# Attention sums of squares after piece 29 of the gating stage, their scales between the third and fourth state-space split

## The chip, the cores and the metric

The kernel runs on one core of a Trainium2 chip. The metric is the device time of one execution in microseconds (us): the median of the timed runs. TensorE (PE) multiplies; its weight loads overlap the multiplies and are listed as PEld. VectorE (DVE), ScalarE (ACT) and GpSimd (POOL) do the element-wise work, SyncE (SP) issues most transfers.

## The reference

One layer of a hybrid encoder over 1088 tokens (1024 of a prompt, 64 of a running stream). The part that the change touches is the end of the layer: both branches are gated, each is normalised by its own root mean square over 1024 columns, and both go through one output projection.

```python
zs = jax.nn.gelu(y_ssm, approximate=False)
y_ssm = zs * jax.nn.sigmoid(zs @ w_glu + b_glu)        # the gating stage
y_ssm = y_ssm * jax.nn.silu(z_ssm)
y_ssm = _rmsnorm(y_ssm, ssm_ng)
...
y_att = _rmsnorm(o * jax.nn.silu(z_att), att_ng)       # o: attention output, 8 heads of 128
y = jnp.concatenate([y_ssm, y_att], axis=-1)
x = x + (y @ w_out)
```

## The kernel before, in words

All matrices are kept transposed (features on the 128 partitions, 1088 tokens along the row). Large products are made in **pieces**: `Weights.multiply` (L176) multiplies a weight tile of 256 input rows by 128 output columns with all tokens, in 18 matmuls (two row blocks, three products of a high and a low part, three column groups `COLS`). ACT makes the high part of the weight (`split_hi`, L166, instruction on L169), DVE the low part (`split_lo`, L171, on L173), each four pieces ahead of its use; SP loads the raw weight into one of four buffers as soon as the split that used it last is done (`load`, L160). Every engine walks through the program in the order in which its own block was written, and waits on counted semaphores.

The stages around the change, in order:

- The attention loop over 8 heads, 32 pieces a head. Each head's gated output `ZR` (z) is stored, squared by ACT (L1335, at step `YSQ_AT` = 29 of the next head) and added by POOL to the running sum of squares `SQA` (L1131, which raises `sqa`).
- The **gating stage** (`part(None, False, True, 7)`), 32 pieces, here called g0 to g31, in eight groups of four, with the attention of the last head woven in. After each group ACT takes the sigmoid into `SG` (L1272, trace name QR), DVE multiplies twice (`gate_glu`, L1403 and L1405), ACT squares (`square_glu`, L1235), POOL stores the group to `ys_s` (L1162) and adds the square to `SQS` (L1165, which raises `sqs`). The last head's square (L1335, at step 29) waits until seven additions to `SQS` are done, because it shares the buffer `QG` (trace name KR), and POOL's last addition to `SQA` waits for that square. The sigmoid of the last group waits until the store of the seventh group has landed (L1270).
- **Between the stages** ACT and DVE turn the eight state-space tiles into high and low parts: `split_ys` (L1252, L1256) and `rest_ys` (L1418). Tiles 0 to 6 come back from memory (`load_ys`, L1095: two of them after each of g28 to g30 has been multiplied, the seventh after g31), tile 7 follows the last gating (`gate_glu(7)`, `square_glu(7)`).
- The **output stage**, 16 chunks of 8 pieces; the pieces of the first chunk are here called c0 to c7. c0 to c3 take the attention half into the PSUM tensor `GB`, c4 to c7 the state-space half into `TB`. In the first chunk the norm scales are made on the way, once for each half (w = 1 attention, w = 0 state space): `sums(w)` (PE, 9 products of `SQA` or `SQS` with a column of ones, L1700), `scales(w)` (DVE: mean, then after ACT's `root(w)`, L1363, reciprocals, and a diagonal matrix `DG`, L1501 to L1512), `broadcast(w)` (PE, ones times diagonal, L1711 and L1713) and `spread(w)` (ACT, copies to SBUF, L1369). `SUM_AT`, `SCALE_AT`, `ROOT_AT` and `BC_AT` (L1064) give the step after which each engine issues them: for w = 1 after c0 the sums, scales and root, after c2 the broadcast; for w = 0 after c4 and c6. `split_hi`/`split_lo` of step s in this chunk are for piece s + 4, so that of c4 stands at step 0, just ahead of `root(1)` and `scales(1)`. c4 waits for its weight parts and for `spread(1)`.

Of the kernel before, what the change touches and what calls it, by code (L numbers as in the profile page):

```python
# [23 lines left out]
NH, HD = 8, 128  # L24
# [3 lines left out]
P = 128  # L28
TOK = SEQ + DEC
KT = D_MODEL // P  # L30
TT = SEQ // P + 1
# [19 lines left out]
def build_kernel(nc, x_prompt, x_sample, cache_k, cache_v, cache_logf, state_ssm_re, state_ssm_im,  # L51
# [8 lines left out]
    V, S, G, T = nc.vector, nc.scalar, nc.gpsimd, nc.tensor  # L60
# [3 lines left out]
    def sem(name):  # L64
        if name not in sems:
            sems[name] = nc.alloc_semaphore(name=f"{name}_{phase[0]}")
        return sems[name]
# [54 lines left out]
    with ctx:  # L122
# [4 lines left out]
        ones = sb("ones", [P, P])  # L127
# [7 lines left out]
        TB = ctx.enter_context(nc.psum_tensor("TB", [P, 5 * 512], f32))  # L135

        def group(bank, b, p=slice(0, P)):

            return bank[p, 512 * b:512 * b + COLS[b][1]]

        def cols(a, b):

            return a[:, COLS[b][0]:COLS[b][0] + COLS[b][1]]
# [57 lines left out]
        with ExitStack() as st:  # L201
# [42 lines left out]
            e = {n: sem("gate_" + n) for n in names}  # L244
# [6 lines left out]
            with nc.Block() as block:  # L251
# [157 lines left out]
                def _(dve):  # L409
# [109 lines left out]
                    for (src, dst), (_, low) in zip(halves(GB, fx, slice(0, NH)), halves(GB, fl)):  # L519
                        ins = V.scalar_tensor_tensor(dst, src, bf[:], low, ALU.add, ALU.add)  # L520
# [77 lines left out]
        with ExitStack() as st:  # L598
# [33 lines left out]
            e = {n: sem("ssm_" + n) for n in names}  # L632
# [360 lines left out]
        with ExitStack() as st:  # L993
# [13 lines left out]
            NR = 9  # L1007
# [3 lines left out]
            e = {n: sem("att_" + n) for n in names}  # L1011

            KG = D_SSM // P
# [5 lines left out]
            RB = (SQS, SQA)  # L1019
# [15 lines left out]
            f = {n: sem("out_" + n) for n in onames}  # L1035
# [9 lines left out]
            def raw(slot):  # L1045

                return slot.bitcast(f32)
# [13 lines left out]
            RW = TOK // REC  # L1061
            Z_AT = {26: (0, 1), 27: (2, 3), 28: (4, 5), 30: (6, 7)}
            YA_AT = {1: 0, 4: 1, 6: 2, 9: 3, 11: 4, 14: 5, 17: 6, 29: 7}
            SUM_AT, SCALE_AT, ROOT_AT, BC_AT = {0: 1, 4: 0}, {0: 1, 4: 0}, {0: 1, 4: 0}, {2: 1, 6: 0}  # L1064
            TR_AT = 2

            def keys(i):

                return (P * (i + 1), P) if i < NR - 1 else (PAST + DEC, DEC)

            def row_at(s, at):

                return ROWS[at.index(s)], at.index(s)

            with nc.Block() as block:
# [144 lines left out]
                def _(act):  # L1220
# [8 lines left out]
                    def square_glu(n):  # L1229
                        act.wait_ge(e["yg"], n + 1)  # L1230
                        if n:
                            act.wait_ge(e["sqs"], n)
                        if n == KG - 1:
                            act.wait_ge(e["sqa"], NH)
                        S.activation(QG[:], SG[:], ACT.Square).then_inc(e["sqg"], 1)  # L1235
# [13 lines left out]
                    def split_ys(k):  # L1249
                        if k < KG - 1:  # L1250
                            act.wait_ge(ysin[k], 16)
                            S.activation(YH[:, k], raw(XL[:, k]), ACT.Copy, scale=vec[:, 16 + k:17 + k]).then_inc(f["yshi"], 1)  # L1252
                        else:
                            act.wait_ge(e["yg"], KG)
                            act.wait_ge(W.mm, W.multiplied(OUT0 - 1))
                            S.activation(YH[:, k], SG[:], ACT.Copy, scale=vec[:, 16 + k:17 + k]).then_inc(f["yshi"], 1)  # L1256
# [109 lines left out]
                    def spread(w):  # L1366
                        act.wait_ge(f["bc_mm"], 2 - w)
                        for b in range(3):
                            S.copy(cols(RB[w], b), group((GB, TB)[w], b)).then_inc(f["bc"], 1)  # L1369
                    for k in range(KG - 1):  # L1370
                        split_ys(k)
                    square_glu(KG - 1)
                    split_ys(KG - 1)
# [17 lines left out]
                def _(dve):  # L1391
# [7 lines left out]
                    def gate_glu(n):  # L1399

                        dve.wait_ge(e["sig"], 2 * n + 2)
                        dve.wait_ge(e["zs_in"], 32 * (n + 1))
                        V.tensor_tensor(SG[:], SG[:], ZG[:], ALU.mult).then_inc(e["y1"], 1)  # L1403
                        dve.wait_ge(e["y1"], n + 1)
                        V.tensor_tensor(SG[:], SG[:], ZS, ALU.mult).then_inc(e["yg"], 1)  # L1405
# [10 lines left out]
                    def rest_ys(k):  # L1416
                        dve.wait_ge(f["yshi"], k + 1)
                        V.scalar_tensor_tensor(YL[:, k], raw(XL[:, k]) if k < KG - 1 else SG[:], vec[:, 16 + k:17 + k],  # L1418
                                               YH[:, k].bitcast(f32), ALU.mult, ALU.subtract).then_inc(f["yslo"], 1)
# [95 lines left out]
                    def take_att(n, b):  # L1515

                        dve.wait_ge(W.mm, W.multiplied(out_piece(n, HPC - 1)))
                        if isinstance(n, int) and n == 0:
                            dve.wait_ge(f["bc"], 3)
                        for (src, dst), (_, r) in zip(halves(GB, OT[b]), halves(GB, RB[1])):  # L1520
                            V.tensor_tensor(dst, src, r, ALU.mult).then_inc(f["ea"], 1)
# [20 lines left out]
                                        TB[:, 3 * 512:5 * 512].rearrange("p (m n) -> p m n", n=P), ALU.add).then_inc(f["add"], 1)  # L1542

                    for k in range(KG - 1):
                        rest_ys(k)
                    gate_glu(KG - 1)
                    rest_ys(KG - 1)
# [22 lines left out]
                def _(pe):  # L1570
                    W.credit("pe")

                    def part(h, gemm, att, ha):
                        for s in range(NPC):
                            if gemm:
# [9 lines left out]
                                k = PIECE * (s % 8)  # L1585
# [10 lines left out]
                                           free=free if s % GP == 0 else None)  # L1596
                            if gemm and s - 1 in RT_AT:
                                pe.wait_ge(e["rt"], 2 * h + RT_AT[s - 1] + 1)
                            if att and s in O_AT:

                                i, p = row_at(s, O_AT)
                                w, n = keys(i)
                                pe.wait_ge(e["pt_act"], NR * ha + p + 1)
                                if 4 <= i < NR - 1:
                                    pe.wait_ge(e["pt_dve"], 4 * ha + i - 3)
                                if p:
                                    pe.wait_ge(e["y"], NR * ha + p)
                                O = TB[:, 4 * 512:4 * 512 + n]
                                if i < NR - 1:
                                    for b in range(i + 1):  # L1610
                                        ins = T.matmul(O, VT[:, b], PT[:, b * P:(b + 1) * P], start=b == 0, stop=b == i)  # L1611
                                else:
                                    T.matmul(O, CV[:], PT[:, 0:DEC], start=True, stop=False)
                                    ins = T.matmul(O, VT[0:DEC, TT - 1], PT[0:DEC, P:P + DEC], start=False, stop=True)
                                ins.then_inc(e["o_mm"], 1)
                            if att and s in S_AT:
                                i, p = row_at(s, S_AT)
                                w, n = keys(i)
# [9 lines left out]
                                if i < NR - 1:  # L1628
# [4 lines left out]
                                    ins = T.matmul(TB[:, w - P:w], identb[:], maskb[:], start=False, stop=True)  # L1633
                                else:
# [4 lines left out]
                                    ins = T.matmul(TB[0:DEC, PAST:w], identb[0:DEC, 0:DEC], maskb[0:DEC, 0:DEC],  # L1639
                                                   start=False, stop=True)  # L1640
# [5 lines left out]
                            if att and s in T_AT:  # L1646
                                i, p = row_at(s, T_AT)
                                w, n = keys(i)
# [5 lines left out]
                                if i < NR - 1:  # L1654
                                    for b in range(i + 1):
                                        ins = T.transpose(TB[:, 1024 + b * P:1024 + (b + 1) * P], PR[:, b * P:(b + 1) * P], ident[:])  # L1656
                                else:
                                    stand(pe, "pe")
                                    T.transpose(TB[:, 1024:1024 + DEC], PR[0:DEC, 0:PAST], ident[0:DEC, 0:DEC])
                                    ins = T.transpose(TB[0:DEC, 1024 + P:1024 + P + DEC], PR[0:DEC, PAST:w], ident[0:DEC, 0:DEC])  # L1660
                                ins.then_inc(e["pt_mm"], 1)
                            if gemm and s in SS_AT:

                                w, p = SS_AT[s]
# [4 lines left out]
                                for c, d, n in ((0, 0, 512), (512, 512, 512), (SEQ, 4 * 512 + P, DEC)):  # L1669
                                    ins = T.matmul(TB[:, d:d + n], ones[:], SQ[:, c:c + n], start=True, stop=True)  # L1670
                                ins.then_inc(e["ss_mm"], 1)
                            if gemm and s in (KT_AT, VT_AT):
# [9 lines left out]
                                for m in range(TT):  # L1682
                                    n = min(P, TOK - m * P)
                                    d = base + m * P if m < TT - 1 else 4 * 512
                                    ins = T.transpose(TB[0:n, d:d + P], src[:, m * P:m * P + n], ident[:])  # L1685
                                ins.then_inc(e[name + "_mm"], 1)
                    part(0, True, False, None)
                    with pe.Fori(1, NH) as h:
                        part(h, True, True, h - 1)
                    part(None, False, True, NH - 1)  # L1690

                    def sums(w):
                        if w:
                            pe.wait_ge(e["sqa"], NH)
                            pe.wait_ge(e["y"], NR * NH)
                        else:
                            pe.wait_ge(e["sqs"], KG)
                        for m in range(TT):
                            n = min(P, TOK - m * P)
                            ins = T.matmul(TB[0:n, 4 * 512 + TT * w + m:4 * 512 + TT * w + m + 1], RB[w][:, m * P:m * P + n],  # L1700
                                           ones[:, 0:1], start=True, stop=True)
                        ins.then_inc(f["ss"], 1)

                    def broadcast(w):
                        pe.wait_ge(f["dg"], 2 - w)
# [91 lines left out]
```

## Time and profile before

| | us |
|---|---|
| median of 3 runs | 2391.18 (2389.49 to 2395.77) |
| profiled execution | 2393.34 |
| its span, first to last instruction | 2391.8 |
| PE busy in it | 2143.6 (90%) |
| DVE, ACT, POOL busy | 1027.2, 692.6, 442.0 |
| mean granted clock of PE, as a share of 2.4 GHz | 0.947 |

A timeline line reads: start, time covered, engine, line of the kernel, operation, output tile <- input tiles, shapes, count, and in brackets how long the engine had been idle before it and what ended that wait. Adjacent like instructions are merged. PEclk in a table of windows is the granted clock, 1.00 at 2.4 GHz and 0.50 at 1.2 GHz.

### The profile page before, as it was taken

The numbers are of one execution on the slowest core, as the hardware profiler recorded it, in microseconds if no ns is written. First come the engines' busy times: TensorE is split into PE (matmuls) and PEld (weight loads), VectorE is DVE, ScalarE is ACT, GpSimd is POOL, SyncE is SP. The second block draws the span as 40 slices with busy tenths as digits, with TensorE's granted clock in tenths as the row PEclk, the third lists the DMA queues.
The fourth block names the chain that finished last, engine by engine and source line by source line (L and its number), as shares of the span: only waits on it lengthen the run. The fifth ranks groups of instructions, "written<-read, shape, count | busy, mean of one in ns | idle before, by whom it ended". The sixth has DMA issues, their size and how long they took to land.

```text
span 2391.8 us, 36293 instructions
## 1 busy us (share of the span) xinstructions
PE 2143.6 (90%) x12932; PEld 2038.3 (85%) x12932; DVE 1027.2 (43%) x1929; ACT 692.6 (29%) x1386; POOL 442.0 (18%) x635
## 2 busy tenths in 40 slices
PE   2549788887988799999999999999998989999997
PEld 2538788887878699999999999999998878999997
DVE  4763535444453333344434343525255553323332
ACT  3312122122212223333333333333335551111110
POOL 0032542344144100010101000010102221222221
PEclk8669999898999899999999999999999999999999
DMA  4121121121112122121212112121226452332331
GB/s 125 62 63 53 37 63 40 41 58 49 53 39 59 45 47 65 34 74 33 75 31 65 43 45 62 41 66 33 73 58 234 128 168 64 86 93 79 89 87 55
DMA packets 196804, 162.48 MB, mean 68 GB/s; under 512 B 27818, under 2 KB 178508, under 8 KB 195412
## 3 DMA queue, kind: packets, MB, share of 16 engines
q1 hardware_dynamic: 177060, 101.18, 15.9%
q0 software_dynamic: 14432, 49.49, 6.8%
q10 hardware_dynamic: 5264, 11.19, 1.3%
q8 instruction: 28, 0.46, 0.1%
q14 instruction: 20, 0.16, 0.0%
HBM read 124.92 MB, written 36.88 MB: 68 GB/s over the span
## 4 chain that ended last, share of the span: by engine, by line
PE 60%; DVE 2%; DMA 1%; ACT 1%; issue 1%; POOL 0%; DVEq 0%; SPq 0%; ACTq 0%; POOLq 0%
PE GB L185 42%; PE TB L185 8%; PE TB L1611 3%; PE TB L1632 2%; PE TB L1670 1%; PE TB L1656 1%; DMA ys_s<-QR 1%; PE TB L1685 1%; PE TB L1725 1%; DMA XL<-ys_s 0%; DVE QR L1405 0%; DVE QR L1403 0%; ACT whi L169 0%; ACT L1227 0%; ACT QR L1272 0%
## 5 line engine op out<-in xcount | busy, mean ns | idle before, releaser
L185 PE MATMUL GB<-XH,whi 128*128 128x384 f32 (+1 forms) x2880 | 673.3, 342 | 88.6 <-DVE wlo L173 74.2
L173 DVE TENSOR_TENSOR wlo<-wraw,whi 128x256 fp32r<-128x256 f32 x548 | 253.7, 469 | 913.3 <-ACT whi L169 911.0
L185 PE MATMUL GB<-XL,whi 128*128 128x384 f32 (+1 forms) x2880 | 645.4, 332 | 0.0
L185 PE MATMUL GB<-XH,wlo 128*128 128x384 f32 (+1 forms) x2880 | 643.8, 332 | 0.0
L185 PEld LDWEIGHTS GB<-XH,whi 128*128 128x128 f32 x2880 | 492.7, 192 | 112.0 <-DVE wlo L173 56.3
L169 ACT CAST whi<-wraw 128x256 fp32r<-128x256 f32 x548 | 221.8, 406 | 1087.0 <-PE GB L185 896.6
L185 PEld LDWEIGHTS GB<-XL,whi 128*128 128x128 f32 x2880 | 501.5, 192 | 0.0
L185 PEld LDWEIGHTS GB<-XH,wlo 128*128 128x128 f32 x2880 | 500.4, 191 | 0.0
L1129 POOL DMA_DIRECT2D ya_s<-ZR x7 | 4.0, 578 | 755.5 <-DVE ZR L1447 755.5
L1474 DVE RECIPROCAL SQ<-SQ 128x136 f32<-128x136 f32 x128 | 127.6, 997 | 1.1
L1305 ACT ACTIVATE PR<-PR,nmx 128x128 f32<-128x128 f32 (+8 forms) x72 | 53.4, 742 | 160.5 <-DVE nmx L1460 160.5
L185 PE MATMUL TB<-XH,whi 128*128 128x384 f32 (+1 forms) x384 | 84.8, 329 | 0.0
L185 PE MATMUL TB<-XL,whi 128*128 128x384 f32 (+1 forms) x384 | 84.6, 328 | 0.0
L185 PE MATMUL TB<-XH,wlo 128*128 128x384 f32 (+1 forms) x384 | 84.6, 328 | 0.0
L1227 ACT ACT_TABLE_LOAD x64 | 82.1, 1283 | 1.1
L968 PE MATMUL TB<-U,MT 128*128 128x137 f32 x128 | 37.5, 387 | 45.8 <-DVE H L828 45.8
L1611 PE MATMUL TB<-PT,VT 128*128 128x128 f32 x576 | 74.7, 275 | 0.0
L862 POOL TENSOR_TENSOR SS<-PJ 128x512 f32<-128x512 f32 x8 | 10.3, 1293 | 344.7 <-DMA PJ<-pk_s 344.7
L1632 PE MATMUL TB<-KN,QN 128*128 128x512 f32 (+2 forms) x192 | 72.5, 486 | 0.0
L1611 PEld LDWEIGHTS TB<-PT,VT 128*128 128x128 f32 x576 | 71.5, 191 | 0.4 <-issue 0.3
L968 PEld LDWEIGHTS TB<-U,MT 128*128 128x128 f32 x128 | 30.4, 287 | 48.0 <-issue 48.0
L1458 DVE CUSTOM_DVE_ANT_0 PR<-TB,NCB 128x128 f32<-128x128 f32 (+8 forms) x72 | 51.1, 709 | 35.8 <-PE TB L1633 35.5
(375 smaller groups left out, 2375.9 us busy)
## 6 DMA issues: line engine op xcount, KB each, us to landing
wraw<-in_w_in SPq DMA_DIRECT2D x388, 128.0 KB, 2.2
wraw<-in_w_out SPq DMA_DIRECT2D x128, 128.0 KB, 2.1
xt<-in_x_prompt SPq DMA_DIRECT2D x8, 1024.0 KB, 4.8
NCB<-nc_s POOLq DMA_DIRECT2D x8, 608.0 KB, 4.9
zs_s<-U ACTq DMA_DIRECT2D x8, 544.0 KB, 3.0
zg_s<-UZ ACTq DMA_DIRECT2D x8, 544.0 KB, 2.7
XL<-zg_s SPq DMA_DIRECT2D x8, 544.0 KB, 4.7
VR<-zg_s POOLq DMA_DIRECT2D x8, 544.0 KB, 4.7
```

Of the source, the lines that this page charges most:

```text
L169: S.copy(whi[:, s % SPL], wraw[:, s % RAW]).then_inc(self.hi, 1)
L173: V.tensor_tensor(wlo[:, s % SPL], wraw[:, s % RAW], whi[:, s % SPL].bitcast(f32), ALU.subtract).then_inc(self.lo, 1)
L185: ins = T.matmul(group(GB if bank is None else bank, b), w[:, s % SPL, kk], x[:, k + kk, c:c + n], start=first and kk == 0 and i == 0, sto ...
L968: T.matmul(TB[:, c:c + SC], MT[:, g], Ug[:, g], start=True, stop=False)
L1227: o.then(S.activation(tabs[:], epsc[:], func))
L1305: S.activation(PR[0:n, 0:w], PR[0:n, 0:w], ACT.Exp, bias=nmx[0:n], accum_out=rsum[0:n]).then_inc(e["exp"], 1)
L1458: o.then(V.tensor_tensor_reduce(out=PR[0:n, 0:w], in0=TB[0:n, 0:w], in1=NCB[0:n, c:c + w], scale=1.0, scalar=-3e38, op0=ALU.add, op1=ALU.m ...
L1474: o.then(V.reciprocal(a, a))
L1611: ins = T.matmul(O, VT[:, b], PT[:, b * P:(b + 1) * P], start=b == 0, stop=b == i)
L1632: T.matmul(TB[:, c:c + cw], q, KN[:, c:c + cw], start=True, stop=c + cw < w)
L1656: ins = T.transpose(TB[:, 1024 + b * P:1024 + (b + 1) * P], PR[:, b * P:(b + 1) * P], ident[:])
L1670: ins = T.matmul(TB[:, d:d + n], ones[:], SQ[:, c:c + n], start=True, stop=True)
```

## The change

`sums(1)` is issued in the gating stage, after g29, in place of after c0. `root(1)` and `scales(1)` are issued between the split of state-space tile 2 and that of tile 3 (`ATT_SCALE_K` = 3), in place of after the weight split of c4. `broadcast(1)` and `spread(1)` stand after c1 in place of after c2. The function `sums` is moved up in the text, unchanged. The state-space chain stays where it was.

```diff
-            SUM_AT, SCALE_AT, ROOT_AT, BC_AT = {0: 1, 4: 0}, {0: 1, 4: 0}, {0: 1, 4: 0}, {2: 1, 6: 0}
+            SUM_AT, SCALE_AT, ROOT_AT, BC_AT = {4: 0}, {4: 0}, {4: 0}, {1: 1, 6: 0}
+            ATT_SUM_AT, ATT_SCALE_K = 29, 3
...
                     for k in range(KG - 1):
+                        if k == ATT_SCALE_K:
+                            root(1)
                         split_ys(k)
                     square_glu(KG - 1)
...
                     for k in range(KG - 1):
+                        if k == ATT_SCALE_K:
+                            scales(1)
                         rest_ys(k)
                     gate_glu(KG - 1)
...
+                    def sums(w):
+                        if w:
+                            pe.wait_ge(e["sqa"], NH)
+                            pe.wait_ge(e["y"], NR * NH)
+                        else:
+                            pe.wait_ge(e["sqs"], KG)
+                        for m in range(TT):
+                            n = min(P, TOK - m * P)
+                            ins = T.matmul(TB[0:n, 4 * 512 + TT * w + m:4 * 512 + TT * w + m + 1], RB[w][:, m * P:m * P + n],
+                                           ones[:, 0:1], start=True, stop=True)
+                        ins.then_inc(f["ss"], 1)
+
                     def part(h, gemm, att, ha):
...
                             if gemm and s - 1 in RT_AT:
                                 pe.wait_ge(e["rt"], 2 * h + RT_AT[s - 1] + 1)
+                            if not gemm and s == ATT_SUM_AT:
+                                sums(1)
```

## Rows read from the trace of the kernel before

**Rows 1.** The page: its first line.
```profile
span 2391.8 us, 36293 instructions
```
**Rows 2.** Timeline of PE around the end of the gating stage.
```profile
1942.15 0.66 PE L185 MATMUL GB<-XH,whi 128*128 128x384 f32 x3
...
1953.15 1.24 PE L185 MATMUL GB<-XH,whi 128*128 128x384 f32 x3 [4.86 <-ACT QR L1272]
...
1958.73 2.10 PE L1700 MATMUL TB<-ones,SQA 128*128 128x1 f32 x18
...
1978.79 3.78 PE L1711 MATMUL TB<-KN,ones 128*128 128x384 f32 x6 [10.25 <-DVE KN L1512]
...
1986.07 0.66 PE L185 MATMUL TB<-XH,whi 128*128 128x384 f32 x3
```
**Rows 3.** Windows: length, busy time (instructions) of five engines, PEclk, DMA share, GB/s.
```profile
2012.00:2110.00 98.00, 98.00 (x601) 97.89 (x599) 31.91 (x56) 12.61 (x32) 21.85 (x20) 1.00 0.31 87
```
**Rows 4.** Timeline of ACT, same stretch.
```profile
1942.83 1.11 ACT L1235 ACTIVATE KR<-QR 128x1088 f32<-128x1088 f32 x1 [3.02 <-DVE QR L1405]
...
1947.64 1.11 ACT L1335 ACTIVATE KR<-ZR 128x1088 f32<-128x1088 f32 x1 [2.32 <-POOL SQ L1165]
...
1952.11 1.32 ACT L1272 ACTIVATE QR<-GB,vec 128x768 f32<-128x768 f32 x2 [1.54 <-DMA ys_s<-QR]
...
1955.28 4.48 ACT L1252 ACTIVATE XH<-XL,vec 128x1088 fp32r<-128x1088 f32 x4
...
1970.03 1.11 ACT L1235 ACTIVATE KR<-QR 128x1088 f32<-128x1088 f32 x1 [3.95 <-DVE QR L1405]
```
**Rows 5.** Timeline of POOL, same stretch.
```profile
1944.99 2.56 POOL L1165 TENSOR_TENSOR SQ<-SQ,KR 128x1088 f32<-128x1088 f32 x1
1948.84 2.54 POOL L1131 TENSOR_TENSOR SQA<-SQA,KR 128x1088 f32<-128x1088 f32 x1 [1.28 <-ACT KR L1335]
```
**Rows 6.** Windows of low granted clock, columns as in rows 3.
```profile
1953.10:1958.70 5.60, 5.55 (x18) 5.58 (x19) 2.61 (x3) 5.54 (x8) 0.05 (x1) 0.50 1.03 359
...
1978.80:1983.00 4.20, 4.20 (x9) 2.27 (x9) 0.60 (x2) 0.00 (x0) 0.00 (x0) 0.53 0.22 63
```
**Rows 7.** Timeline of DVE, same stretch.
```profile
1956.52 5.14 DVE L1418 SCALAR_TENSOR_TENSOR XL<-XL,vec,XH 128x1088 fp32r<-128x1088 f32 x4 [0.68 <-ACT XH L1252]
...
1967.39 1.28 DVE L1403 TENSOR_TENSOR QR<-QR,VR 128x1088 f32<-128x1088 f32 x1
...
1972.27 2.65 DVE L1418 SCALAR_TENSOR_TENSOR XL<-QR,vec,XH 128x1088 fp32r<-128x1088 f32 x1 [2.27 <-ACT XH L1256]
1974.84 0.41 DVE L173 TENSOR_TENSOR wlo<-wraw,whi 128x256 fp32r<-128x256 f32 x1
1975.17 0.21 DVE L1501 TENSOR_SCALAR rm<-TB 128x8 f32<-128x8 f32 x2
...
1978.49 0.24 DVE L1512 TENSOR_SCALAR KN<-ident,rm 64x64 f32<-64x64 f32 x1
```
**Rows 8.** ACT's table loads: the one of the root, and that of the first stage's squares.
```profile
1972.54 1.28 ACT L1363 ACT_TABLE_LOAD   x1
...
L324 ACT ACT_TABLE_LOAD x1 | 1.3, 1283 | 5.9 <-DMA xt<-in_x_prompt 5.9
```
**Rows 9.** Tile 6's load on SP's queue, and landing times of such loads.
```profile
1956.34 0.42 SPq L1098 DMA_DIRECT2D XL<-ys_s  x1
...
XL<-ys_s SPq DMA_DIRECT2D x1, 544.0 KB, 8.5
...
XL<-zg_s SPq DMA_DIRECT2D x8, 544.0 KB, 4.7
```
**Rows 10.** PE's other short gaps in the gating stage, and the clock after one.
```profile
1841.36 0.55 PE L1656 MATMUL TB<-ident,PR 128*128 128x128 f32 x3 [2.59 <-DVE PR L1463]
...
1844.00:1845.00 1.00, 1.00 (x5) 1.00 (x4) 0.00 (x0) 0.10 (x1) 0.00 (x0) 0.50 0.20 57
...
1917.78 0.74 PE L185 MATMUL GB<-XH,whi 128*128 128x384 f32 x3 [1.68 <-ACT QR L1272]
```

More of the change, by code:

```diff
@@ L1690, in _ @@
                     part(None, False, True, NH - 1)
[L1692 to L1702, printed above, removed]
                     def broadcast(w):
```

## The prediction, made before the changed kernel was run

> **What bounds the kernel now.** I first read the windows of the output stage: from 2012 to 2110 us PE is busy 98.00 of 98.00 us at full clock [rows 3]. Whatever PE gains or loses ahead of the second chunk is therefore carried to the end one for one. Next the timeline of PE around the seam of the two stages [rows 2]. After g31, PE stands idle for 4.86 us and waits for the last sigmoid (1948.29 to 1953.15). After c2 it stands idle for 10.25 us, up to 1978.79, and waits for the diagonal matrix of the attention half. The change aims at the second gap. It spans 2391.8 us [rows 1], so the whole gap is 0.43% of the kernel. Then the timelines of ACT, POOL and DVE, to see what these gaps stand on [rows 4, 5, 7], and SP's queue [rows 9].
>
> I fix three marks of before. g30 starts at 1942.15, and with g31 it takes 1948.29 - 1942.15 = 6.1 us, so a piece is 3.0 us at full clock [rows 2]. The last sigmoid starts at S = 1952.11 [rows 4]; it is released by the landing of a store, not by PE. c4 starts at 1986.07 [rows 2], which is S + 33.96. I work out when c4 starts after the change, since everything from c4 on is the same work in the same order.
>
> **Part 1: the sums in the gating stage.** PE reaches `sums(1)` at the end of g29, 1942.15. The sums need POOL's eighth addition to SQA. That runs 1948.84 to 1951.38 [rows 5], behind ACT's square of the last head, 1947.64 to 1948.75 [rows 4], which waits for POOL's addition of 1944.99 to 1947.55 [rows 5], which follows the square of group 6 at 1942.83 [rows 4]. None of these waits for g30 or g31, and the change touches none of them, so the time stands: PE waits from 1942.15 to about 1951.5, a new stall of 9.3 us. Queued behind it are g30 and g31, and for their ends wait the sigmoid, the weight splits of c2 and c3 on ACT and DVE, and SP with the loads of tiles 4, 5 and 6. Then the sums take 2.05 us, close to their 2.10 now [rows 2], and g30 and g31 take 6.0 us. At full clock g31 ends at 1951.5 + 2.05 + 6.0 = 1959.6.
>
> The clock adds to this. After the gap of 4.86 us c0 took 5.6 us at a granted clock of 0.50, 2.6 us more than a piece at full clock; after that of 10.25 us the broadcast ran at 0.53 [rows 2, 6]. Even after a gap of 2.59 us a stretch at 0.50 followed, while after one of 1.68 us the first matmuls were as short as elsewhere [rows 10]. For the low clock after the new 9.3 us the bounds are 0 and 7.2 us (both pieces 2.6 us longer, the sums doubled). I take 3.0, near the row of c0 (one piece's worth and a part of the sums). So g31 ends at 1962.6, and the sigmoid starts 0.1 us later: S' = 1962.7, 10.6 us later than now. The store that released it before landed at 1952.1 and is long in.
>
> The Trainium skill, "TensorE: Matmul & The Clock Gate", section "Why this matters for your kernels", warns against leaving PE idle between bursts of matmuls, since the clock then goes back to its half rate. This speaks against the change, which turns two gaps into three or four; the trace agrees, with 0.50 after 4.86 us. Without any low clock c4 would come 4.4 us earlier (3.0 here, 1.4 below) than I forecast.
>
> **Part 2: ACT and DVE after the sigmoid.** Times from S'. ACT: splits of tiles 0, 1, 2 from +3.2 in steps of 1.12 (4.48 for four, starting at 1955.28 [rows 4]), done at +6.6. DVE: the matching rests from +4.4 (1956.52) in steps of 1.285 (5.14 for four) [rows 7], done at +8.3. Now `scales(1)`: from the first instruction at 1975.17 to the end of the diagonal at 1978.73 it takes 3.56 us with the short hand-over to ACT in it [rows 7], so the diagonal is there at +11.85. ACT's table load of 1.28 us [rows 8] lies in ACT's wait for DVE, +6.6 to +8.5, and costs nothing. The squares after it need no load of their own: in the first stage squares and roots alternate, and the squares' line has a single load [rows 8]. If one were needed, it would cost 1.28.
>
> What does DVE lose? The rests of tiles 3 to 6 follow, +11.85 to +17.0 (four of 1.285), gating of tile 7 to +19.6 (1967.39 to 1970.03, with the hand-over [rows 4, 7]), then the same tail as before: from the square at 1970.03 to the end of c4's weight split at 1975.25 is 5.2 us [rows 4, 7]. So c4's weights are ready at +24.9. Before they were ready at 1975.25 - 1952.11 = +23.1: of the 3.56 us inserted, 1.8 show, the rest fills waits for tile loads that DVE had. That needs tile 6 in time: SP issues its load at +4.2 (1956.34 [rows 9]), and it lands after 4.7 us (the median of like loads) to 8.5 us (this load now, beside others) [rows 9], at +8.9 to +12.7; ACT takes it at +12.4. At the worst this costs ACT 0.4 us, which DVE's queue hides. POOL's own work here is not moved; the second residual load still follows the last addition to SQS.
>
> **Part 3: PE after the sigmoid.** c0 starts at +1.0 as before (1953.15 - 1952.11 [rows 2, 4]). The gap before it is now about 1.1 us, too short for a low clock [rows 10]. c0 and c1 end at +7.1. PE waits for the diagonal until +11.9, 4.8 us. The broadcast takes 4.2 us at low clock [rows 6] (bounded below by half of that), c2 and c3 6.0 us: c3 ends at +22.1, or up to +25.0 if the clock stays low through one of them. Then c4 waits for its weights, to +25.0. `spread(1)` on ACT follows the split of c5 at about +22.7 and is done by +23.9, earlier than the weights.
>
> So c4 starts at S' + 25.0 = 1987.7, against 1986.07 now: +1.6 us. The stall at the sums pushes everything back by 10.6, the shorter way between the sigmoid and c4 gives back 33.96 - 25.0 = 9.0. Behind c4 stands one more clock term: the gap of 0 to 3 us ahead of it may leave c4 or the state-space sums at low clock, 0 to 2.8 us; I take 1.4. The state-space chain otherwise runs as before, between c4 and c7, beside PE's work.
>
> Sum: 10.6 - 9.0 + 1.4 = +3.0 us. On the profiled execution, 2393.34 us, this is 2396.3; that execution lies 2.2 us above the median, so the median goes to 2391.18 + 3.0 = 2394.2. A difference under 0.3% (7.2 us) is about what a measurement of this kernel cannot tell from no change.
>
> **The rivals.**
>
> - **The gap just moves, no change (forecast).** For it speaks that both new waits, that for POOL's addition and that for c4's weights, come from rows that the change leaves alone. 2394.2; by its own bounds (clock terms of 0 to 7.2 and 0 to 2.8 in place of 3.0 and 1.4) from 2389.8 to 2399.8.
> - **The sums find their input ready, faster.** If SQA were complete when g29 ends, g31 would end near 1950.3 and the sigmoid would still wait for the store until 1952.11, so S stays and the 9.0 us are a gain, or 7.6 with the clock term: about 2383. Against it stand the rows of POOL: the addition ends 9.2 us after g29 [rows 5]. It would decide from an addition done by 1944. I give it 3 in 100.
> - **The low clock lasts, slower.** The mechanism is PE's clock over sums, g30 and g31: if the new gap of 9.3 us leaves it at 0.50 for all of them, g31 ends at 1966.8, c4 at 1991.9, and with c4 itself at low clock the loss is 5.8 + 2.8 = 8.6: 2399.8. It passes 7.2 us once the low stretches cost together more than 8.6 us. For it: all three gaps of over 2.5 us above were followed by low clock. Against: c0 was the only piece that ran wholly at it. 9 in 100.
> - **The scale chain does not get ahead of c4, same.** If DVE reached `scales(1)` late, because tile 2 or the sums came late, the broadcast would wait on beyond +11.9; up to about 3 us more it only eats the wait of c4 for its weights. Beyond that each us counts once. With a table load of 1.28 and 1.5 us of late tiles: 2397. 6 in 100.
>
> The forecast keeps 82 in 100. Faster by over 0.3%: 3; slower by over 0.3%: 10; within: 87. The range, for 8 in 10, takes the bounds of the clock terms and 1 us for the spread of medians: 2388.5 to 2400.
>
> **What the profile after would show.** PE idle for about 9.3 us after g29, released by POOL's addition (L1131), and the sums behind it; no gap of 10 us after c2, but one of about 5 us ahead of the first broadcast, released by DVE, and one of 0 to 3 us ahead of c4, released by the weight split on DVE. The gap between g31 and c0 shrinks from 4.86 to about 1.1 us. The last sigmoid starts near 1962.7, c4 near 1987.7. The step that could fail most easily is the time at low clock behind the long stall; the next is ACT's and DVE's order after the sigmoid, on which the +24.9 rests. A gap of under 5 us after g29 would overthrow the forecast.

## The result and the profile after

| | before | after |
|---|---|---|
| median of 11 runs | 2392.2 (2389.49 to 2395.77) | 2397.48 (2396.01 to 2399.59) |
| profiled execution | 2393.34 | 2397.48 |
| its span | 2391.8 | 2395.9 |
| mean granted clock | 0.947 | 0.943 |

The ratio after to before is 1.0019, 95% interval 1.0010 to 1.0028: the changed kernel is slower by 2.4 to 6.7 us. That is under 0.3%, but clear of no change. The forecast was +3.0 us. The median before was 2391.18 us with the three runs that the forecast started from; with eight more it is 2392.2.

The timeline of PE in the changed kernel, answering to [rows 2]:

```profile
1950.72 3.87 PE L1586 MATMUL TB<-ones,SQA 128*128 128x1 f32 x18 [9.06 <-POOL SQA L1132]
1954.52 1.27 PE L185 MATMUL GB<-XH,whi 128*128 128x384 f32 x3
...
1960.13 0.67 PE L185 MATMUL GB<-XH,whi 128*128 128x384 f32 x3
...
1964.43 0.74 PE L185 MATMUL GB<-XH,whi 128*128 128x384 f32 x3 [1.13 <-ACT QR L1273]
...
1975.21 3.78 PE L1718 MATMUL TB<-KN,ones 128*128 128x384 f32 x6 [4.56 <-DVE KN L1515]
...
1988.15 0.73 PE L185 MATMUL TB<-XH,whi 128*128 128x384 f32 x3 [1.86 <-DVE wlo L173]
...
1991.22 2.05 PE L1586 MATMUL TB<-ones,SQ 128*128 128x1 f32 x18
```

PE now stands 9.06 us at the sums, released by POOL's last addition, and the sums, g30 (1954.52 to 1960.13) and g31 follow. The gap of 10.25 us ahead of the broadcast is down to 4.56, that after g31 from 4.86 to 1.13, and a new one of 1.86 us stands ahead of c4, released by the weight split on DVE.

ACT, POOL and DVE in the same stretch, answering to [rows 4, 5, 7]:

```profile
1963.39 1.32 ACT L1273 ACTIVATE QR<-GB,vec 128x768 f32<-128x768 f32 x2 [1.06 <-issue]
...
1969.97 1.28 ACT L1364 ACT_TABLE_LOAD   x1
1971.84 0.21 ACT L1364 ACTIVATE rm<-rm 128x8 f32<-128x8 f32 x1 [0.59 <-DVE rm L1504]
```
```profile
1948.12 2.54 POOL L1132 TENSOR_TENSOR SQA<-SQA,KR 128x1088 f32<-128x1088 f32 x1 [1.28 <-ACT KR L1336]
```
```profile
1971.59 0.22 DVE L1504 TENSOR_SCALAR rm<-TB 128x8 f32<-128x8 f32 x2
...
1974.91 0.24 DVE L1515 TENSOR_SCALAR KN<-ident,rm 64x64 f32<-64x64 f32 x1
1975.08 5.12 DVE L1421 SCALAR_TENSOR_TENSOR XL<-XL,vec,XH 128x1088 fp32r<-128x1088 f32 x4
1980.13 1.28 DVE L1406 TENSOR_TENSOR QR<-QR,VR 128x1088 f32<-128x1088 f32 x1
...
1987.63 1.08 DVE L173 TENSOR_TENSOR wlo<-wraw,whi 128x256 fp32r<-128x256 f32 x3
```

The last sigmoid S starts at 1963.39, with nothing left to wait for but g31. The diagonal is there at 1975.15, S + 11.8; the table load lies in ACT's wait. DVE then goes on with tiles 3 to 6, the last gating, tile 7 and only then c4's weights.

The windows of the changed kernel show the clock, answering to [rows 6]: during the sums, during g30, and after the second sums (c5).

```profile
1950.70:1954.50 3.80, 3.78 (x18) 3.76 (x18) 0.00 (x0) 0.00 (x0) 1.48 (x2) 0.50 0.97 340
1954.50:1960.10 5.60, 5.60 (x19) 5.58 (x20) 0.00 (x0) 0.00 (x0) 0.00 (x0) 0.50 0.21 73
1993.20:1997.90 4.70, 4.70 (x21) 4.70 (x20) 3.25 (x13) 0.69 (x3) 0.00 (x0) 0.64 0.11 30
```

**Where the time went.** In the profiled executions g29 ends at times up to 4.7 us apart (1938.80 to 1943.47 us over all kernels here), ahead of anything that was changed, so I compare lengths between four marks of PE's and ACT's timelines: the end of g29, the start of the last sigmoid S, the start of c4, the start of the second chunk. (g29's end is where its last three matmuls begin plus their spacing of 0.50 us: 1942.15 before, 1941.51 after.)

| | g29 to S | S to c4 | c4 to chunk 2 | sum |
|---|---|---|---|---|
| before | 9.96 | 33.96 | 16.36 | 60.28 |
| after | 21.88 | 24.76 | 17.95 | 64.59 |
| difference | +11.9 | -9.2 | +1.6 | +4.3 |

After that PE is busy without a gap, 98.00 of 98.00 us from 2013 on as in [rows 3], so what the stretch costs reaches the end. The stretch is 4.3 us longer; the spans differ by 4.1.

### The profile page after: what moved, and what is told of

Read it like the earlier page. It is cut to its first block, busy times and chain, and to the rows that moved or that the text cites. A ratio compares the mean times of both kernels' runs of the same rounds, so it can differ in the third digit from the quotient of the medians.

```text
span 2395.9 us, 36293 instructions
## 1 busy us (share of the span) xinstructions
PE 2144.4 (89%) x12932; PEld 2038.2 (85%) x12932; DVE 1024.3 (43%) x1929; ACT 692.2 (29%) x1386; POOL 441.9 (18%) x635
## 4 chain that ended last, share of the span: by engine, by line
PE 61%; DVE 2%; ACT 1%; issue 1%; DMA 1%; POOL 1%; DVEq 0%; ACTq 0%; SPq 0%; POOLq 0%
PE GB L185 43%; PE TB L185 8%; PE TB L1630 3%; PE TB L1651 2%; PE TB L1689 1%; PE TB L1675 1%; PE TB L1732 1%; PE TB L1704 1%; DMA ys_s<-QR 1%; DVE QR L1408 0%; ACT L1228 0%; DVE QR L1406 0%; ACT whi L169 0%; DVE XL L1421 0%; PE TB L1586 0%
## 5 line engine op out<-in xcount | busy, mean ns | idle before, releaser
L185 PEld LDWEIGHTS TB<-XH,whi 128*128 128x128 f32 x384 | 65.9, 189 | 2.2 <-DVE XL L1421 2.1
```

The costliest lines, as they stand in the source:

```text
L185: ins = T.matmul(group(GB if bank is None else bank, b), w[:, s % SPL, kk], x[:, k + kk, c:c + n], start=first and kk == 0 and i == 0, sto ...
```

## The experiments

Theory A: the stall in the gating stage costs 11 to 12 us with its low clock, the scale chain ahead of c4 gives back 9. Rival B: the stall is mostly hidden, the loss comes from the scale chain that DVE does ahead of the last gating.

The ratios below are to 27 runs of the kernel before: median 2392.03 us for the sums in other places and the 120 products, 2392.32 us for the rest. Each kernel ran 11 times, except "the sums moved, nothing else" and the fastest one (5 times each).

### Sums after g31, and sums after c0

```diff
-            ATT_SUM_AT, ATT_SCALE_K = 29, 3
+            ATT_SUM_AT, ATT_SCALE_K = 31, 3
```

> The change with the sums taken after g31 in place of g29; root, scales and broadcast as in the change. Theory A (the changed kernel loses because PE stands at the sums while g30, g31 and with them the last sigmoid S wait; the scale chain itself is a gain): PE waits some 3 us at the sums, inside the wait for the store that holds the sigmoid anyway, S comes as early as in the kernel before, and c4 starts at S + 25, so about 9 us faster than before, some 2383. Rival B (the stall in the gating stage costs little, the loss comes from the scale chain put ahead of the last gating on DVE): no faster than before, 2392 to 2397.

Measured 2387.19 us, ratio 0.9979 (0.9970 to 0.9988).

```diff
-            SUM_AT, SCALE_AT, ROOT_AT, BC_AT = {4: 0}, {4: 0}, {4: 0}, {1: 1, 6: 0}
-            ATT_SUM_AT, ATT_SCALE_K = 29, 3
+            SUM_AT, SCALE_AT, ROOT_AT, BC_AT = {0: 1, 4: 0}, {4: 0}, {4: 0}, {1: 1, 6: 0}
+            ATT_SUM_AT, ATT_SCALE_K = None, 3
```

> The change with the sums back after c0, as before; root and scales between the splits of tiles 2 and 3, broadcast after c1. Theory A: no stall in the gating stage, DVE waits a few tenths for the sums (they end at S + 8.6, DVE is there at S + 8.3), c4 at about S + 25: about 9 us faster than before, 2383. Rival B: no faster than before, 2392 to 2397.

Measured 2387.57 us, ratio 0.9984 (0.9975 to 0.9993).

Both are faster than before and 10 us faster than the changed kernel, so B falls: the scale chain between the tile splits is a gain, the place of the sums is the loss. But the gain is 4 to 5 us, not the 9 that A named. PE's timeline with the sums after g31:

```profile
1948.08 3.37 PE L1586 MATMUL TB<-ones,SQA 128*128 128x1 f32 x18 [3.14 <-POOL SQA L1132]
...
1961.00 1.99 PE L1718 MATMUL TB<-KN,ones 128*128 128x384 f32 x6 [1.52 <-DVE KN L1515]
...
1973.89 1.25 PE L185 MATMUL TB<-XH,whi 128*128 128x384 f32 x3 [4.35 <-DVE wlo L173]
```

And with the sums after c0:

```profile
1962.58 1.88 PE L1718 MATMUL TB<-KN,ones 128*128 128x384 f32 x6
...
1974.68 0.75 PE L185 MATMUL TB<-XH,whi 128*128 128x384 f32 x3 [3.67 <-DVE wlo L173]
```

| | g29 to S | S to c4 | c4 to chunk 2 | sum |
|---|---|---|---|---|
| sums after g31 | 10.39 | 24.70 | 20.43 | 55.52 |
| sums after c0 | 10.38 | 24.71 | 19.47 | 54.56 |

S to c4 is shorter by 9.3 us as said; PE's wait for c4's weights lies inside that stretch. What is missing from the gain stands behind c4, where the stretch is longer by 3.1 to 4.1 us: after waits of 3.7 and 4.4 us the pieces run partly at low clock. With the sums after c0, c4 took 4.6 us and c5, behind the second sums, as long, where 3.0 is the length at full clock; with the sums after g31, c4 took 5.5 us. Windows of c4 and c5 with the sums after c0:

```profile
1974.68:1979.29 4.61, 4.61 (x19) 4.61 (x20) 2.16 (x5) 0.00 (x0) 0.15 (x1) 0.63 0.90 233
1981.26:1985.82 4.56, 4.56 (x20) 4.56 (x19) 2.92 (x12) 0.30 (x2) 0.00 (x0) 0.64 0.10 29
```

### The sums moved, nothing else

```diff
-            SUM_AT, SCALE_AT, ROOT_AT, BC_AT = {4: 0}, {4: 0}, {4: 0}, {1: 1, 6: 0}
-            ATT_SUM_AT, ATT_SCALE_K = 29, 3
+            SUM_AT, SCALE_AT, ROOT_AT, BC_AT = {4: 0}, {0: 1, 4: 0}, {0: 1, 4: 0}, {2: 1, 6: 0}
+            ATT_SUM_AT, ATT_SCALE_K = 29, None
```

> Only the sums moved to after g29; root, scales and broadcast where they were before. Theory A: S is 11 to 12 us late as in the changed kernel, and from S to c4 it takes 34 us as before: some 2406, 9 us slower than the changed kernel and 14 slower than before. Rival B: 2392 to 2395.

Measured 2403.73 us, ratio 1.0053 (1.0039 to 1.0066), 11.7 us over the 2392.03 of the same comparison. PE's timeline:

```profile
1950.27 3.87 PE L1586 MATMUL TB<-ones,SQA 128*128 128x1 f32 x18 [9.06 <-POOL SQA L1132]
...
1986.72 3.78 PE L1718 MATMUL TB<-KN,ones 128*128 128x384 f32 x6 [14.38 <-DVE KN L1515]
```

DVE's timeline, the rests of tiles 0 to 6:

```profile
1966.49 8.93 DVE L1421 SCALAR_TENSOR_TENSOR XL<-XL,vec,XH 128x1088 fp32r<-128x1088 f32 x7 [0.68 <-ACT XH L1253]
```

ACT's timeline in the kernel before, where it waits for tile loads:

```profile
1961.88 2.53 ACT L1252 ACTIVATE XH<-XL,vec 128x1088 fp32r<-128x1088 f32 x2 [2.12 <-DMA XL<-ys_s]
```

The stall is the same 9.06 us, and the wait for the diagonal is there in full. It even grew from 10.25 to 14.38: counted from S, c2 ended 6.2 us earlier than before (full clock, and no sums between c0 and c1), but the diagonal was only 2.0 us earlier. It was earlier because DVE now did the seven rests without a pause, where before there had been pauses of 1.47 and 0.31 us between them, behind ACT's waits of 2.12 and 0.46 us for tile loads. The time is 2 us better than expected by two small terms: S came 21.0 us after g29 and not 21.9, and c4 came 32.5 us after S and not 34.0. The four kernels make a square: before 2392.0, sums moved 2403.7, chain moved (sums after c0) 2387.6, both moved 2397.5. The sums cost 10 to 12 us in either row, the chain gives 4 to 6 in either column.

### The wait taken away at its source

The last head's square goes to `KN`, free by then, at step 28 and not behind the seventh addition to `SQS`; POOL adds it ahead of its work for the last group. The diff leaves out the lines that take the old square away and let POOL's addition read `KN`.

```diff
+                            if not gemm and s == 28:
+                                act.wait_ge(e["y"], NR * NH)
+                                S.activation(KN[:], ZR[:], ACT.Square).then_inc(e["ysq"], 1)
                             if not gemm and s % GP == 0 and s:
                                 square_glu(s // GP - 1)
...
                         else:
+                            if n == KG - 1:
+                                part(None, False, True, NH - 1)
                             pool.wait_ge(e["yg"], n)
```

> The changed kernel with its wait at the sums taken away at the source: the last head's square goes into KN (free by then) at step 28, ahead of the square of group 6, and POOL adds it to SQA ahead of the seventh group's transfers and addition. Theory A: SQA is complete about 1.4 us after g29 instead of 9.1, PE runs on, S comes some 10.2 us after the end of g29 as in the kernel before, c4 25 us behind S with a wait of some 4 us ahead of it and low clock behind it, as the sums after c0 and after g31 showed: 4 to 5 us faster than before, 2387 to 2388. If instead the place of the sums in PE's order costs something of its own, above 2390.

Measured 2388.57 us, ratio 0.9981 (0.9972 to 0.9990). PE's timeline:

```profile
1943.52 2.78 PE L1587 MATMUL TB<-ones,SQA 128*128 128x1 f32 x18 [1.59 <-POOL SQA L1132]
1946.23 1.27 PE L185 MATMUL GB<-XH,whi 128*128 128x384 f32 x3
...
1956.02 0.74 PE L185 MATMUL GB<-XH,whi 128*128 128x384 f32 x3 [1.13 <-ACT QR L1274]
```

The sums stay after g29, and the stall shrinks to 1.59 us: the kernel is 9 us faster than the changed one. The wait is the cause, not the place. S comes 13.2 us after g29 (1954.97 less 1941.78), not 10.2 as expected: the sums took 2.7 us in place of 2.05, and g30 5.5 (1946.23 to 1951.73) in place of 3.0, at a granted clock of 0.51, though the gap ahead of the sums was only 1.59 us.

### PE kept busy in the stall

```diff
+                                pe.wait_ge(e["y"], NR * NH)
+                                for _ in range(FILL):
+                                    T.matmul(TB[:, 0:P], identb[:], identb[:], start=True, stop=True)
                                 sums(1)
```

With `FILL` = 120:

> The changed kernel with 120 bf16 products of 128 columns that nobody reads, issued on PE after g29 and ahead of the sums, so that PE is busy in most of the stall and comes out of it at full clock. It does extra work that the result doesn't need. If the low clock behind the stall is worth the 4.5 us that the two traces show (sums 3.87 in place of 2.05, g30 5.6 in place of 3.0), S comes 4.5 us earlier than in the changed kernel and the time is about 2393; if the low clock is no cause of its own, 2397.5.

Measured 2395.25 us, ratio 1.0013 (1.0004 to 1.0022). With `FILL` = 155:

> The changed kernel with 155 in place of 120 products that nobody reads ahead of the sums (120 took 6.9 us of the 9.1 us stall). The clock should stay up through sums, g30 and g31: S 17.4 us after the end of g29 (9.1 + 2.05 + 6.0 + 0.1) in place of 21.9, and the time 4.5 us under the changed kernel, 2393. If the clock falls all the same, 2395 as with 120.

Measured 2393.53 us, ratio 1.0005 (0.9996 to 1.0014). Windows of the latter: the filler, the sums, and then g30.

```profile
1941.06:1949.90 8.84, 8.83 (x157) 8.65 (x155) 4.58 (x3) 3.61 (x4) 6.32 (x5) 1.00 0.95 311
1950.30:1952.40 2.10, 2.09 (x19) 2.06 (x19) 0.00 (x0) 0.00 (x0) 1.48 (x2) 1.00 0.97 345
1952.40:1956.50 4.10, 4.10 (x17) 4.10 (x16) 0.00 (x0) 0.00 (x0) 0.00 (x0) 0.58 0.71 244
```

The sums now run at full clock (2.10 us in place of 3.80), so the low clock behind the stall is a cost of its own. But the clock falls right after them all the same, and g30 takes 4.6 us (1952.39 to 1957.03), where it took 5.6 in the changed kernel. In both kernels S comes 19.2 us after g29: 2.7 us better than in the changed kernel, not the 4.5 expected. That the medians lie 2.2 and 4.0 us under it is within what their spread allows; the expected 2393 was met by the second median, but not by the way it was expected.

### c4's weights ahead of the last gating

On the kernel with the sums after c0: the split of c4's weights and `spread(1)` are issued ahead of the last gating and its square. The diff leaves out the lines that skip both in their old places.

```diff
                         split_ys(k)
+                    W.split_hi(out_piece(0, SPL), SPL, (OUT0 + SPL) // RAW + 1)
+                    spread(1)
                     square_glu(KG - 1)
                     split_ys(KG - 1)
...
                         rest_ys(k)
+                    W.split_lo(out_piece(0, SPL), SPL)
                     gate_glu(KG - 1)
                     rest_ys(KG - 1)
```

> The sums back after c0, root and scales between tiles 2 and 3 as in the change, and, new, the weight split of c4 on ACT and DVE and the spread on ACT put ahead of the last gating and its square. Theory A, second part (what is left of the gain is eaten by PE's wait of 3.7 to 4.4 us for c4's weights, which stand in ACT's and DVE's queues behind the last gating, and by the low clock behind that wait, 3 to 4 us): c4 follows c3 at once at about S + 21, and the time falls from 2387.6 to some 2381. Rival: c4's wait is for something else (tile data, TB), and the time stays at 2387 to 2388.

Measured 2380.94 us, ratio 0.9948 (0.9934 to 0.9962): 11.4 us faster than before, the fastest of all. DVE's and ACT's timelines show the moved split and spread:

```profile
1968.36 0.41 DVE L173 TENSOR_TENSOR wlo<-wraw,whi 128x256 fp32r<-128x256 f32 x1
1968.69 1.27 DVE L1408 TENSOR_TENSOR QR<-QR,VR 128x1088 f32<-128x1088 f32 x1
```
```profile
1966.61 1.19 ACT L1370 COPY SQA<-TB 128x384 f32<-128x384 f32 x3 [1.57 <-PE TB L1723]
```

c4 starts at 1972.61, 21.5 us after S (1951.14), directly behind c3. Its windows (c4, then c5 behind the second sums):

```profile
1972.61:1975.61 3.00, 3.00 (x20) 3.00 (x19) 2.04 (x1) 1.83 (x4) 2.70 (x2) 1.00 0.00 0
1977.59:1982.22 4.63, 4.63 (x21) 4.63 (x20) 3.99 (x16) 0.30 (x2) 0.00 (x0) 0.63 0.80 222
```

c4 is at full clock, with no gap ahead of it. The stretch from g29 to chunk 2 is 49.4 us (10.07 + 21.47 + 17.87), 10.9 under that of before.

The same edit on the changed kernel:

> The changed kernel with the weight split of c4 and the spread put ahead of the last gating. Theory A: PE's wait of 1.9 us ahead of c4 goes and the low clock on c5 (1.6 us) with it or not: 1.9 to 3.5 us under the changed kernel, 2394 to 2395.6; it stays slower than before, since the stall at the sums stays.

Measured 2393.64 us, ratio 1.0001 (0.9992 to 1.0010): 3.8 us under the changed kernel, a little more than the 1.9 to 3.5 expected, and no longer slower than before, nor faster. In its trace c4 follows c3 without a gap, c5 runs at full clock (1.00), and the stall of 9.06 us at the sums is still there and eats the whole gain.

## Why the prediction was right

The forecast was "the gap just moves": 2394.2 against a median of 2391.18, +3.0 us; measured +5.3 between the medians, 4.5 by the ratio, 4.3 in the traces. Sign and mechanism held; one clock term was too small, and another was of about the right size but fell on another piece. The forecast median of 2394.2 was 3.3 us under the measured one, of which 1.0 us is the median before, which rose with more runs. By its steps:

- **The stall at the sums.** Forecast 9.3 us, released by POOL's eighth addition; measured 9.06. Taking away the queueing that makes that addition late took 9 us off the time, so this is the cause, shown and not only argued.
- **The low clock behind it.** Forecast 3.0 us out of 0 to 7.2; the trace has sums of 3.80, g30 of 5.61 and g31 of 3.02, 12.4 in place of the 8.05 at full clock: 4.4 us. This term was mis-sized by 1.4 us and is the larger part of what the sum missed. I had placed it by c0 alone and gave the sums only part of a loss; in fact they took nearly twice as long and g30 as long as c0 before. The rule of the Trainium skill ("TensorE: Matmul & The Clock Gate", "Why this matters for your kernels") that gaps between bursts bring the half rate back held behind this stall: 0.50 after 9.06 us. Behind the new gaps of 1.13 and 1.86 us, c0 and c4 ran at full clock.
- **S 10.6 us later.** Measured 11.9 from g29, by the term above.
- **The scale chain.** The diagonal at S + 11.85, measured + 11.8; wait ahead of the broadcast 4.8, measured 4.56. The table load cost nothing, and no second one came.
- **c4 at S + 25.0.** Measured 24.76, with 1.86 us of waiting ahead of it where 0 to 3 was said. DVE's and ACT's order after the sigmoid was read rightly, and moving c4's split and the spread ahead of the last gating took PE's wait ahead of c4 away, as that reading says. The two were moved together; which of them alone would do was not tried.
- **1.4 us of low clock on c4 or the second sums.** Measured 1.6, but c4 and the sums ran at full clock; it fell on c5, behind the sums. The size was right with the place wrong, so it was partly luck.
- **The rivals.** The lasting low clock (slower by over 0.3%) stayed at 4.4 + 1.6 = 6.0 us, under the 8.6 at which it decides. The rival of ready input did not occur, and its price was too rosy: with most of the wait taken away the time was 2388.6 and not 2383. From S on it went as priced (24.8 us to c4, 1.6 us of low clock on c5), but S did not stay: it came 13.2 us after g29 and not 10.0, by the low clock on the sums and g30.

The mis-sized term could have been read larger from the trace of before: behind the gap of 4.86 us not only c0 was slow, but c1 behind the sums too, 4.4 us in place of 3.0, at a granted clock of 0.67. With c0's 2.6 us this makes 4.0 us behind one gap, near the 4.4 measured.

```profile
1960.80:1965.10 4.30, 4.30 (x19) 4.30 (x19) 2.83 (x3) 2.63 (x3) 0.00 (x0) 0.67 0.25 95
```

One thing was missed by the expectations of the experiments rather than by the prediction: S to c4 was priced rightly at 9 us of gain, but I left out that a kernel which is early at c4 waits there longer, 3.7 to 4.4 us, and that c4 and c5 behind such a wait run at low clock. The kernels with late sums gave 4 to 5 us and not 9 for that reason.

## What to carry to other kernels

Before moving a step up in an in-order engine's queue, look up in the trace when its input is complete; what is moved ahead of that moment blocks everything behind it, here two pieces, the last sigmoid and the whole chain after it. A gain ahead of the next rendezvous only counts up to that rendezvous: c4's weights stood behind the last gating, and only with their split (0.4 us on each of ACT and DVE) and the spread (1.2 us) moved too was the shorter scale chain worth 11 us rather than 5. Add to each new long gap of PE what it costs in clock: here 4.4 us behind one of 9.06 us.

## What the runs showed of the hardware

The granted clock also fell where PE had not been idle. With 155 products ahead of them and a wait of 0.42 us, the sums (nine products with one column) ran at 1.00, and g30 right behind them at 0.58. In the fastest kernel PE ran c1 to c4 and the second sums without a gap, and c5 behind these ran at 0.63, 4.6 us in place of 3.0. The same sums at 1989.07 in the kernel before were followed by a piece at full clock:

```profile
1991.05:1994.15 3.10, 3.10 (x20) 3.10 (x19) 2.35 (x11) 0.30 (x2) 0.00 (x0) 1.00 0.16 42
```

Over the ten kernels here c5 ran partly at low clock in seven and at 1.00 in three: the kernel before, the one with only the sums moved, and the changed one with c4's weights early. In these three the first broadcast had started at low clock (3.78 us) and c4 followed c3 without a gap; each of the seven others lacks one of the two or both. Whether that makes the difference was not tried; it is left open.

DVE was also held by POOL: the rest of tile 7, which reads two tensors in SBUF, took 2.65 us in [rows 7] where its like take 1.285, beside an addition on POOL (1971.29 to 1973.77). When the early square put POOL's addition beside the gating on DVE, that multiply, 1.29 us elsewhere, took 3.47:

```profile
1941.14 3.47 DVE L1409 TENSOR_TENSOR QR<-QR,KO 128x1088 f32<-128x1088 f32 x1
```
```profile
1940.54 2.93 POOL L1132 TENSOR_TENSOR SQA<-SQA,KN 128x1088 f32<-128x1088 f32 x1 [9.78 <-ACT KN L1344]
```

The Trainium skill, "SBUF — State Buffer", section "SBUF: two separate sides", says of a DVE operation with two inputs in SBUF and a GpSimd operation that reads SBUF that the second to start is blocked until the first has finished. The trace agrees: POOL's addition ended at 1943.47, and the multiply 1.14 us after it, which is about its own length; in the kernel before, the rest of tile 7 ended 1.15 us after POOL's addition.
